# Attention stage: where the output turn stands in TensorE's slot

### What is the reference?

```python
def mla_attention(q_nope, q_rope, k_nope, k_rope, v):
    ...
    def block(args):
        qn, qr = args
        s = (jnp.einsum('bqhd,bkhd->bhqk', qn, k_nope)
             + jnp.einsum('bqhd,bkd->bhqk', qr, k_rope)).astype(jnp.float32) * scale
        p = jax.nn.softmax(s, axis=-1).astype(v.dtype)
        return jnp.einsum('bhqk,bkhd->bqhd', p, v)
```

### What does the change do?

`turn_out` stood between the two key tiles of `score(g + 2)` in the slot g of a turn. It now stands ahead of `score(g + 2)`. The two turns that come after the last score already stood in that place and are as before. What is computed and each wait stay the same.

```diff
@@ -1229,8 +1229,6 @@
                     wait_from_one(pe, s["lo_made"], g - 1)
                     q_cols = slice(512 * qb, 512 * (qb + 1))
                     for z in range(2):
-                        if z == 1 and g - LATE in turn_slot:
-                            turn_out(turn_slot[g - LATE], min(g - LATE + AHEAD, TOTAL))
                         rows = slice((key_tile(j) + z) * P, (key_tile(j) + z + 1) * P)
                         ins = mm3(pe, ps[:, 2 * (g % 2) + z, :], (kT[b][0][0:KQ + 1, rows], kT[b][1][0:KQ + 1, rows]),
                                   (qT[b][0][0:KQ + 1, q_cols], qT[b][1][0:KQ + 1, q_cols]), True, True)
@@ -1274,8 +1272,8 @@
                     ins.then_inc(s["out_turned"], 1)
 
                 for g in range(-AHEAD, TOTAL + 3):
-                    if g in turn_slot and g + LATE >= TOTAL:
-                        turn_out(turn_slot[g], TOTAL)
+                    if g in turn_slot:
+                        turn_out(turn_slot[g], min(g + AHEAD, TOTAL))
                     if 0 <= g + LATE < TOTAL:
                         score(g + LATE)
                     if g + AHEAD < TOTAL and g not in turn_slot:
```

### What does the profiler show before the change?

The page is one execution under the profiler, slowest core; times in us unless marked ns, Lnnn a source line. Parts: engine busy times, 40 slices in busy tenths (PEclk is TensorE's granted clock), DMA queues, the critical chain, the costliest instruction groups (busy, mean ns, idle before and its releaser), DMA issues. The chain is left out here.

```text
span 3637.7 us, 51342 instructions
## 1 busy us (share of the span) xinstructions
PE 3439.8 (95%) x18882; PEld 2940.2 (81%) x18882; DVE 2217.7 (61%) x3905; ACT 1571.8 (43%) x2018; POOL 835.3 (23%) x412
## 2 busy tenths in 40 slices
PE   7999979997999999997899679999999999999996
PEld 6888868885777777775687569999999999999996
DVE  5444457676888888885545565555555555555578
ACT  2111134444777777775323313333333333333466
POOL 0000000004777777765111101111111111111102
PEclk9999989997999999998999779999999999999998
DMA  4333357766213333201433325555555555555676
GB/s 147 110 110 110 110 186 246 261 245 170 50 32 57 59 57 57 51 14 39 158 130 131 116 93 165 163 166 167 167 167 167 167 167 167 167 167 167 194 255 210
DMA packets 348112, 506.10 MB, mean 139 GB/s; under 512 B 106288, under 2 KB 242224, under 8 KB 342736
## 3 DMA queue, kind: packets, MB, share of 16 engines
q1 hardware_dynamic: 335104, 458.56, 39.9%
q0 software_dynamic: 12880, 45.88, 5.6%
HBM read 366.02 MB, written 138.36 MB: 139 GB/s over the span
## 5 line engine op out<-in xcount | busy, mean ns | idle before, releaser
L63 PE MATMUL psum<-xeT_hi,w_hi 128*128 128x320 f32 x2048 | 634.9, 310 | 0.0
L65 PE MATMUL psum<-xeT_hi,w_lo 128*128 128x320 f32 x2048 | 633.4, 309 | 0.0
L64 PE MATMUL psum<-xeT_lo,w_hi 128*128 128x320 f32 x2048 | 633.3, 309 | 0.0
L1341 POOL TENSOR_TENSOR added<-added,p_hi 128x1024 f32<-128x1024 f32 x192 | 459.4, 2393 | 143.4 <-ACT p_hi L1295 142.8
L2251 DVE TENSOR_TENSOR w_lo<-w_raw,w_hi 128x2048 fp32r<-128x2048 f32 x190 | 427.6, 2285 | 32.3 <-ACT w_hi L2086 32.3
L2086 ACT ACTIVATE w_hi<-w_raw 128x2048 fp32r<-128x2048 f32 x192 | 358.5, 1907 | 188.5 <-PE psum L65 187.2
L1377 DVE TENSOR_TENSOR p_lo<-psum,p_hi 128x1024 fp32r<-128x1024 f32 x272 | 332.5, 1222 | 88.9 <-ACT psum L1297 87.6
L63 PEld LDWEIGHTS psum<-xeT_hi,w_hi 128*128 128x128 f32 x2048 | 384.6, 188 | 0.9
L64 PEld LDWEIGHTS psum<-xeT_lo,w_hi 128*128 128x128 f32 x2048 | 384.6, 188 | 0.6
L65 PEld LDWEIGHTS psum<-xeT_hi,w_lo 128*128 128x128 f32 x2048 | 384.6, 188 | 0.0
L1295 ACT ACTIVATE p_hi<-psum 128x1024 fp32r<-128x1024 f32 x272 | 279.1, 1026 | 195.8 <-PE psum L65 195.8
(11 more groups left out here) (358 smaller groups left out, 7083.7 us busy)
## 6 DMA issues: line engine op xcount, KB each, us to landing
w_raw<-in_w_gate SPq DMA_DIRECT2D x64, 1024.0 KB, 5.9
w_raw<-in_w_up SPq DMA_DIRECT2D x64, 1024.0 KB, 7.6
w_raw<-in_w_down SPq DMA_DIRECT2D x64, 1024.0 KB, 5.4
xT<-xaT SPq DMA_DIRECT2D x20, 1024.0 KB, 6.4
rec<-rec SPq DMA_DIRECT2D x20, 768.0 KB, 3.6
recb<-rec SPq DMA_DIRECT2D x20, 768.0 KB, 5.2
xa<-in_x SPq DMA_DIRECT2D x20, 512.0 KB, 4.9
cq_hi<-xT SPq DMA_DIRECT2D x20, 512.0 KB, 6.3
```

What stands on the lines that cost most here:

```text
L63: pe.matmul(out, a[0], b[0], start=first, stop=False)
L64: pe.matmul(out, a[0], b[1], start=False, stop=False)
L65: return pe.matmul(out, a[1], b[0], start=False, stop=last)
L1341: g.tensor_tensor(acc[:], so_far, p_hi[at % 4][:].bitcast(F32), ALU.add).then_inc(s["p_added"], 1)
```

### How fast was the old version?

| | before |
|---|---|
| time, median of 3 runs | 3636.07 us (3633.23 to 3639.49) |
| profiled execution: its own time, its span | 3639.49 us, 3637.7 us |
| mean granted clock of TensorE | 0.97 |
| TensorE busy, whole span | 3439.8 us (95%) |
| 1100 to 1200 us (inside attention): TensorE, VectorE, ScalarE, GpSimd busy | 99.43, 85.28, 71.36, 70.95 us |
| granted clock in that stretch | 1.00 |

### Did it help?

Run time went up by 0.51%.

The kernel after takes 3655.11 us (median; 3649.64 to 3656.42) against 3634.27 us before on the same occasion: a ratio of 1.0051, 95% interval 1.0037 to 1.0066. It is slower: the medians lie 20.8 us apart, the means, which the ratio goes by, about 18.5. The two profiled executions themselves were 3639.49 us (span 3637.7) before and 3652.21 us (span 3650.4) after, 12.7 us apart.

A forecast was written before the change was run, and what follows sets the result against it. TensorE was taken to set the pace in the attention stage. 31 x 0.4 + 7 x 0.6 = 17 us of added time gave 3653 us, 8 times in 10 between 3644 and 3660, with 0.86 for slower.

The forecast's parts named there:

- TensorE sets the pace, and outside the turning slots its weight loads follow without a gap: Attention stage: the other engines wait for TensorE, and the change moves no work between engines; no size of its own.
- The wait is exposed, 0.70 us per turn: Ahead of the output turn: TensorE stands idle about 0.7 us until VectorE's maximum leaves bank 5, no longer covered by z=0 score.
- The turn starts at the same moment as before: Start of the output turn: still set by the end of VectorE's reduction in bank 5, at the same 1211.9 us.
- A turn from a drained engine is shorter, 1.58 instead of 1.76 us: The output turn itself: starting after TensorE has run empty, it takes 1.58 us instead of 1.76, giving back 0.18.
- The unit's wait for the summed output goes, worth 0.1 us of its 0.23: Unit's load after the mix: comes later, no longer idles 0.23 us for VectorE's sum; 0.1 counted, as partly hidden.
- +0.4 us for ordinary turns, +0.6 for the second turn after a head's end, 17 us in all: Whole-kernel sum: 31 turns at +0.4 us, seven at +0.6 us (moved score's 0.70 less 0.1), two unchanged: 17 us.
- The strongest way to the other side: Not slower: full 0.23 and later 0.36 us maximum wait come back, about -3 us, 3633; chances 0.04 faster, 0.10 within 0.2%.

### Why was the prediction right, and what in it was off?

The main cause: the output turn needs PSUM banks 5 and 6, and VectorE's last reduction there ends 0.7 us after TensorE has run out of earlier work. Before, half of a score (three matmuls, 0.70 us) ran in that gap; with the turn ahead of the score TensorE stands idle in it. With the awaited reduction halved, from 1.22 to 0.69 us, and the turn left ahead of the score, the stage went back from 851.4 to 834.5 us (before: 834.6) and the kernel to 3638.2 us, 1.0005 of the kernel before (0.9995 to 1.0015); the same cut in the kernel before changed nothing clear of scatter (0.9999, 0.9990 to 1.0009).

- *TensorE sets the pace, and outside the turning slots its weight loads follow without a gap.* Right in the main, with TensorE busy 99.43 of 100 us in the middle of the stage before. But there were gaps in other slots too, as 9.3 us in 28 waits for ScalarE's copy of the output; they stayed as they were.
- *The wait is exposed, 0.70 us per turn.* Right: in the profile after, the idle time ahead of an ordinary turn is 0.70 us, ended by VectorE's maximum, in 30 of the 31 ordinary turns (the last one has no unit ahead of it). TensorE takes its matmuls in order, so the score behind the turn can't fill the gap: in the trace the first score load comes after the turn's last. The Trainium skill, page "PSUM — Partial Sum Buffer", section "Engine vs sequencer instructions", says that matmuls start and complete in program order; the trace agrees in the order of starts, with the turn's matmuls from 1184.55 to 1186.04 us and the score's first at 1186.15.
- *The turn starts at the same moment as before.* Nearly: it starts 0.05 us behind the reduction's end, where it was 0.09 (medians), so about 0.03 us came back that the forecast did not count.
- *A turn from a drained engine is shorter, 1.58 instead of 1.76 us.* Right: the ordinary turn took 1.58 us in the profile after.
- *The unit's wait for the summed output goes, worth 0.1 us of its 0.23.* The wait went, but the term was twice what came back: from the turn's end to the next slot's first load took 2.02 us before and 2.67 after, where 2.02 + 0.70 for the moved score would be 2.72. So 0.05 us came back. The trace shows why: of the 0.23 us in which the load queue stood idle, no idle time showed at the matmuls.
- *+0.4 us for ordinary turns, +0.6 for the second turn after a head's end, 17 us in all.* The intervals between mixes give 0.43 and 0.59, and the stage grew by 16.8 us, or by 17.9 without its last interval, in which the granted clock had fallen in the kernel before alone. That the 0.4 came out so closely has some luck in it: the wait of the unit gave back 0.05 us less than forecast and the earlier start of the turn 0.03 more. The median time grew from 3634.27 to 3655.11 us (ratio 1.0051, interval 1.0037 to 1.0066), where 3653 us from 3636.07 was forecast.
- *The strongest way to the other side, that the later wait of the unit for its maximum shrinks too.* It did not: 13.0 us in 36 waits before and after. That wait runs from one unit to the next, and both moved together.
- *Could the score, and with it the exponentials, coming later have cost the time instead?* The forecast did not weigh this. The run with the halved reduction does not settle it, as the exponentials came forward with the turn there (4.17 us behind the mix ahead of it; 4.68 in the kernel after, 4.20 before). TensorE's own waits do: what it waited for behind the exponentials was the same before and after, to 0.2 us (8.0 us for the low part of the probabilities, 9.3 us for ScalarE's copies of the output, 1.8 and 2.0 us at seven more mixes), while its wait ahead of the turn grew from 2.1 to 26.7 us.

For the neighbouring places of the turn, where I had expected one wait on either side to set the size, only the direction held. With the turn behind both key tiles the kernel took 3747.36 us (1.0305), far more than the unit's exposed wait of 0.56 us per turn: a multiplication of VectorE then fell into an addition of GpSimd and took 2.49 us instead of 0.425, and the interval between the two units behind a turn grew by 1.71 us; the granted clock of TensorE was lower there too, 0.97 against 1.00. And with the slot's mix put ahead of the turn the kernel still took 3648.7 us (1.0039), although the wait ahead of the turn was gone: the unit's wait for the output grew to 0.46 us, and in seven slots a mix waited 0.92 us instead of 0.24 for ScalarE's copy, which had come behind a late score. Whether some other filler brings the early turn below the kernel before was not tried.

### What carries over to other kernels?

On an engine that works in order, an instruction with a wait should stand behind about as much independent work as the wait is long: find the end of what it waits for (here the reduction's end, 0.7 us after the engine came free), and count what stands ahead of it. The work behind it has the same sum to meet for whoever needs its result, so look at both waits before moving it, and look as well at what the engines that follow will then run beside: the size of a loss can come from there. To test such a wait, shorten what is waited for, in both kernels; the order of the work then stays as it is. But all that follows comes forward with it, so read as well which waits of the engine that sets the pace have grown, and which have not.

### What did the runs show of the hardware?

A multiplication on VectorE of 128x256 float32, both inputs in SBUF, took 0.425 us where no addition of GpSimd was running at its start, and 2.49 us where it started within a 2.39 us addition, in 38 of 38 cases, ending 0.28 to 0.29 us after that addition. The reduction, which reads PSUM alone, and the making of the low part, which reads PSUM and one SBUF tile, kept their times beside running additions (1.23 and 1.22 us in the kernel before). The Trainium skill, page "SBUF — State Buffer", section "Who interferes with whom", says that a VectorE instruction with two SBUF inputs contends with a GpSimd instruction that reads SBUF, and that the one that comes second waits until the first is done; the traces agree, with 2.49 us against 0.425. A shift of about half a microsecond decided between the two: in the kernel before the addition started at the soonest 0.34 us after the multiplication, and with the turn behind both key tiles 0.17 us ahead of it.
